# Column spans of the two output projections in a two-layer trunk kernel

## What was changed

The two stages get column spans of their own; all other products keep 364, 364 and 360. `out` takes 512, 512 and 64 columns in the same three banks. `rout` takes four spans of 272 columns in four banks, 0 to 3 for even jobs and 4 to 7 for odd ones. `residual` reads the banks accordingly: in `out` one instruction of 1024 columns and one of 64, in `rout` one of 1088 (4 x 272).

```diff
+        def cuts_of(stage):
+            return {"out": SPANS, "rout": [(272 * n, 272) for n in range(4)]}.get(stage, CUTS)
+
+        def cut_bank(stage, q, b):
+            return (4 if stage == "rout" else 3) * q + b
+
+        def square_pieces(stage, q):
+
+            if stage == "rout":
+                return [(ps[:, q * 4 * BANK:(q + 1) * 4 * BANK].rearrange("p (b c) -> p b c", c=BANK)[:, :, 0:272], 0, T)]
+            return [(pset(q, 0, 1024), 0, 1024), (pset(q, 1024, TS), 1024, TS)]
+
+        def like_square(stage, t):
+            return t.rearrange("p (b c) -> p b c", c=272) if stage == "rout" else t
...
# residual (VectorE)
-                    for part, at, n in pieces(q):
-                        zp = like(z[:, at:at + n], at)
+                    for part, at, n in square_pieces(stage, q):
+                        zp = like_square(stage, z[:, at:at + n])
...
# dense (TensorE)
-                        for b, (at, cols) in enumerate(CUTS):
-                            last = mm(bank(3 * q + b, cols), wt[j % 2][:, k * P:(k + 1) * P], xs(rhs, k, at, cols),
+                        for b, (at, cols) in enumerate(cuts_of(stage)):
+                            last = mm(bank(cut_bank(stage, q, b), cols), wt[j % 2][:, k * P:(k + 1) * P], xs(rhs, k, at, cols),
```

## The program it belongs to

```python
# block 0 (even_mixer):
out = jnp.concatenate([o_h, o_d], axis=-1) @ W['w_out_even'][j]
...
# block 1 (rwkv7_mixer):
out = (y.reshape(B, L, D).astype(x.dtype) * g) @ W['rw_w_o'][j]
...
# both blocks (trunk):
x = layer_norm(ALPHA * x + h, W['ln1_g'][i], W['ln1_b'][i])
hid = jax.nn.relu(x @ W['mlp_up'][i])
```

## Baseline

| what | before |
|---|---|
| device time, median of 3 runs | 4250.04 us (4248.49 to 4250.23) |
| span of the profiled execution | 4243.7 us |
| mean granted TensorE clock over the span | 0.955 |
| PE (TensorE matmul) busy | 3842.2 us, 91% of the span |
| PEld (TensorE weight load) busy | 3377.2 us, 80% |
| DVE (VectorE) busy | 1625.8 us, 38% |
| ACT (ScalarE) busy | 1167.0 us, 27% |
| chain of work that ended last: PE | 78% |

### Its profile

One profiled execution on the slowest core, in us unless ns is written; L12 is line 12 of the kernel. 1 busy time (PEld: TensorE's weight loads), 2 busy tenths in 40 slices (PEclk: granted clock), 3 DMA queues, 4 the chain that ended last, 5 costly groups with the idle time before them and its releaser, 6 DMA issues.

```text
span 4243.7 us, 83996 instructions
## 1 busy us (share of the span) xinstructions
PE 3842.2 (91%) x36015; PEld 3377.2 (80%) x36015; DVE 1625.8 (38%) x2141; ACT 1167.0 (27%) x1626; POOL 277.3 (7%) x462
## 2 busy tenths in 40 slices
PE   7989897969899999989899888888878999999989
PEld 5656565758899999979598776666667999999978
DVE  3444343543423232352622254555435323232352
ACT  3231323231312121231122244544423212111131
POOL 2111111010000000000300011111100000000000
PEclk9989898989999999999999898999989999999989
DMA  2222222121111111111122211000010111111112
GB/s 85 82 56 76 61 68 69 32 84 33 39 45 40 46 45 46 45 28 38 52 78 77 72 36 33 26 29 29 22 34 25 45 42 48 41 45 46 40 34 69
DMA packets 312449, 206.08 MB, mean 49 GB/s; under 512 B 26280, under 2 KB 298334, under 8 KB 312094
## 3 DMA queue, kind: packets, MB, share of 16 engines
q1 hardware_dynamic: 298416, 165.32, 13.6%
q0 software_dynamic: 9152, 21.77, 1.8%
q10 hardware_dynamic: 4526, 13.66, 0.8%
HBM read 173.66 MB, written 27.04 MB: 47 GB/s over the span
## 4 chain that ended last, share of the span: by engine, by line
PE 78%; DVE 8%; ACT 4%; issue 3%; SPq 2%; DVEq 1%; ACTq 1%; PEldq 1%; PEld 1%; POOLq 1%; DMA 0%; POOL 0%
PE ps L1681 77%; ACT big L656 2%; SPq L320 1%; DVE big L1437 1%; SPq L304 1%; DVE xa L1357 1%; ACT xa L656 1%; ACT ring L656 1%; PEld ps L1681 1%; ACTq L763 1%; DVE big L1269 1%; DVE h_hi L1100 1%; DVE ring L1100 1%; DVE small L1245 1%; DVE big L1100 1%
## 5 line engine op out<-in xcount | busy, mean ns | idle before, releaser
L1681 PE MATMUL ps<-h_hi,wparts 128*128 128x364 f32 (+1 forms) x4992 | 1002.3, 331 | 38.6 <-DVE h_lo L1353 20.8
L1681 PEld LDWEIGHTS ps<-h_hi,wparts 128*128 128x128 f32 x4992 | 859.1, 189 | 41.6 <-DVE h_lo L1353 23.0
L1681 PE MATMUL ps<-x_lo,wparts 128*128 128x364 f32 (+1 forms) x3360 | 698.3, 332 | 36.5 <-DVE h_hi L1100 30.0
L1681 PE MATMUL ps<-x_hi,wparts 128*128 128x364 f32 (+1 forms) x3072 | 604.9, 332 | 39.6 <-DVE x_lo L1353 21.2
L1681 PEld LDWEIGHTS ps<-x_lo,wparts 128*128 128x128 f32 x3360 | 583.5, 190 | 40.5 <-issue 25.5
L1681 PEld LDWEIGHTS ps<-x_hi,wparts 128*128 128x128 f32 x3072 | 527.2, 190 | 44.2 <-issue 24.6
L1681 PE MATMUL ps<-h_lo,wparts 128*128 128x364 f32 (+1 forms) x2112 | 468.5, 330 | 0.0
L656 ACT ACTIVATE big<-ps 128x512 f32<-128x512 f32 (+10 forms) x334 | 199.6, 621 | 950.9 <-PE ps L1681 492.2
L656 ACT ACTIVATE wparts<-ring 128x1024 fp32r<-128x1024 f32 x200 | 200.5, 1003 | 928.0 <-PE ps L1681 906.1
L1681 PE MATMUL ps<-big 64*64 64x64 f32 (+6 forms) x7192 | 322.7, 266 | 72.9 <-DMA big<-in_cache_v 26.2
L1100 DVE TENSOR_TENSOR wparts<-ring,wparts 128x1024 fp32r<-128x1024 f32 x200 | 232.3, 1161 | 384.6 <-ACT wparts L656 359.7
(11 more groups left out here) (228 smaller groups left out, 3281.7 us busy)
## 6 DMA issues: line engine op xcount, KB each, us to landing
ring<-in_mlp_up SPq DMA_DIRECT2D x64, 512.0 KB, 4.1
ring<-in_mlp_down SPq DMA_DIRECT2D x64, 512.0 KB, 3.9
ring<-in_w_in_even SPq DMA_DIRECT2D x28, 512.0 KB, 7.0
rkv_scratch<-big ACTq DMA_DIRECT2D x24, 544.0 KB, 2.7
big<-rkv_scratch SPq DMA_DIRECT2D x24, 544.0 KB, 4.7
big<-in_cache_k SPq DMA_DIRECT2D x160, 64.0 KB, 1.9
big<-in_cache_v SPq DMA_DIRECT2D x160, 64.0 KB, 1.9
ring<-in_ple_gate SPq DMA_DIRECT2D x16, 512.0 KB, 4.0
```

The lines of the kernel that those rows point to most:

```text
L1681: return pe.matmul(out, lhsT, rhs, start=start, stop=stop, skip_group_check=True)
```

## Measured

About level: a run takes 0.28% more time than it did.

| what | before | after |
|---|---|---|
| device time, median | 4249.26 us (8 runs, 4242.61 to 4254.49) | 4259.81 us (8 runs, 4255.34 to 4269.99) |
| ratio to before | 1 | 1.0028, 95% interval 1.0017 to 1.0040 |
| the profiled execution's span | 4243.7 us | 4253.7 us |
| stage `out` (block 0), first matmul to the end of the last job | 97.99 us | 112.04 us |
| stage `rout` (block 1), the same | 97.67 us | 97.66 us |

The change is slower by 10.55 us in the medians; the interval is 7.2 to 17.0 us (0.0017 and 0.0040 times 4249.26 us). Both medians mix executions at different granted clocks: among those with a mean of 0.955 or 0.956 the medians are 4243.6 us before (four of the 13 that ran beside a later experiment) and 4259.7 us after (six of the eight here), 16 us apart.

A forecast was written before the change was run, and what follows sets the result against it. TensorE was taken to bound both output projections. The first block's +13.6 us and the second's +2 us made +15.6 us, nearly all on the path that sets the end: about 4265 us, 4254 to 4284 us eight times in ten.

The forecast's parts named there:

- 569 ns a triple: First block's output projection: forecast for matmuls of 512, 512 and 64 columns, 71 ns over 498 ns, on 192 triples.
- +13.6 us: First block's output projection: forecast loss from 71 ns on each of 192 triples.
- The 115 ns: First block: forecast length of a 64-column matmul, taken from f32 products cut 512, 512, 64.
- The length of a load: TensorE: a load of 128 weight columns holds the array's input about 107 ns; hidden under 364 columns, not under 64.
- the charge of "some 14 ns" lost on each matmul: Both output projections: each matmul loses some 14 ns beyond its columns at 2.4 GHz (166 ns against 152 for 364).
- +2 us for its fourth matmul: Second block's output projection: four matmuls of 113 + 14 ns make 508 ns, +10 ns on each of 192.
- The first block's sum: First block, per triple: 2 x (213 + 14) + 115 = 569 ns against 498 ns, +13.6 us in all.
- The rival with a floor of 166 ns under every weight load: Both output projections: every weight load takes at least 166 ns, both lose more, some 4300 us; no chance of its own.
- The way to "not slower": First block: no 14 ns loss at 512 columns, half load estimate, 491 ns a triple, about 4251 us; within 0.2% 0.16.

## Review

### Why the prediction was right, and which of its terms was wrong

The forecast was 4265 us, 4254 to 4284 us; 4259.81 us was measured, slower by 10.55 us (7.2 to 17.0 us) where 15.6 us were forecast.

The main cause of the measured loss, shown: in the first block the span of 64 columns is too short to cover the weight load of the next matmul. The load takes 0.11 us (the next load begins that much later in the timeline), the 64 columns 27 ns. TensorE waits for the rest, once in each of 192 triples, and the first block's output projection grows from 97.99 to 112.04 us, by 73 ns a triple. Halving just that next load (with half of its output features left out) took the stage down to 102.80 us; halving the short matmul's own load left it at 111.40 us; and doubling the short span to 128 columns, with 480 in the others, still left the load 0.11 us long, with the stage at 107.33 us.

- The first block: 569 ns a triple were forecast against 498 ns; the starts of the weight loads show 574 against 500 ns. As a stage, +13.6 us were forecast and 14.05 us measured. That it comes so near is in part luck, because two errors cancel: the two long matmuls were put at 227 ns each and take about 10 ns more together (the loads start 0.24 and 0.23 us apart), and the short one was put at 115 ns and takes 0.11 us. The 115 ns came from products in f32 and not fp32r. That its matmuls and VectorE's read of the last job lie on the path that sets the end held: the read took 1.35 us before and after.
- The length of a load was estimated at 107 ns, from records of loads of 64 and 128 columns that differ by 53 ns. The pairs under the short matmul measure it directly: 0.11 us for 128 columns, 0.05 us for 64. The Trainium skill, "TensorE: Matmul & The Clock Gate", section "LDWEIGHTS (loading the stationary operand)", puts a load at its number of columns divided by 1.2 in ns; worked out for 128 columns that is an estimate of 107 ns, and for 64 of 53 ns. The trace agrees, with 0.11 and 0.05 us.
- The step that failed is the charge of "some 14 ns" lost on each matmul. It split 166 ns for about 364 columns into columns at 2.4 GHz and a fixed loss, and so charged the second block +2 us for its fourth matmul. But there 768 matmuls of 272 columns took 97.66 us and 576 of 364 and 360 took 97.67 us, and a set of four and a set of three both take 0.50 us. The loss goes with the columns, about 0.46 ns each, and not with the matmul. With the second block's spans changed alone, the kernel took 0.9993 times the time of before (0.9983 to 1.0003). The first block's sum was hardly touched by this step, because a span of 512 columns has much the same length either way: 227 ns by the fixed loss, 0.46 x 512 = 235 ns by the column.
- The rival with a floor of 166 ns under every weight load, at some 4300 us, is out: the matmuls of 272 columns, each with a load of its own, start 125 ns apart.
- The way to "not slower" needed two things: no loss at 512 columns, and an fp32r load of half the estimate. Neither held: 512 columns take 0.23 to 0.24 us and not 213 ns, and the load is the full 0.11 us.

Between the 14.05 us of the stage and the 10.55 us of the medians there is a difference that the runs don't assign. It lies within the interval of 7.2 to 17.0 us. In the two profiled executions the spans differ by 10.0 us: the stage begins 7.1 us earlier after (935.46 against 942.58 us) though the code ahead of it is the same, and the stretch from its end to the start of the second block's stage is 3.1 us longer. In the other four traces the stage begins between 931.42 and 944.25 us, with no order by kernel, so I read this as scatter between executions and not as time given back by the change. The granted clock may have part in it: over the first 460 us it was 0.96 before and 0.97 after. That is not shown.

The Trainium skill, "TensorE: Matmul & The Clock Gate", section "The mechanism", says in its list of what overlaps that a weight load overlaps a running matmul only where the two use different groups of rows. By that line a load would add 0.11 us to every matmul here, before and after. The trace differs: matmuls of 272 columns with loads of all 128 rows start 125 ns apart, where 113 ns of columns and 0.11 us of load in a row would take over 220 ns. The text ahead of that list in the same section also lets a load for the background weight buffer run ahead of matmuls in flight, and such an overlap is what the trace shows (125 ns and not over 220 ns).

### What to carry to other kernels

When a product is cut into spans, each span has to last at least as long as the weight load of the matmul behind it; here 0.11 us for 128 weight columns, which 272 columns (125 ns) covered and 128 and 64 did not; no length between 128 and 272 was tried. Equal spans of 272 columns cost nothing more than spans of 364, even with one more matmul, while two spans of 512 columns with a rest of 64 pay for the rest as if it were about a load long. That a load is exposed is read from the distance between the starts of weight loads, not from their busy share, which fell here from 40.00 to 34.02 us in 40 us just as the loads became the limit.

### What the runs showed of the hardware that was not expected

- An fp32r column costs about 0.46 ns at a granted clock of 1.00, in spans of 272 as of 364 (125 ns for 272 columns, 0.50 us for 1088 in three spans), and not the 0.417 ns of one cycle at 2.4 GHz. Why was not tried.
- Records of weight loads do not show how long the array is held: a load of 128 columns has a record of 0.19 us, but the next may begin 0.11 us after it; one of 64 columns held up the next for about 0.05 us.
